# Dividing the 1152 tokens of a TensorE unit into 256, 512 and 384 columns, all 24 products of one width in a row

## The chip, the cores and the metric

The kernel runs on one core of one Trainium2 chip. The metric is the device time of one execution in microseconds (us); smaller is better. A run's time is the median of three executions; a profile is taken of one further execution.

## What is computed

The reference is one inference step of one layer of a streaming encoder trunk, for 1024 tokens of a first chunk and 8 x 16 tokens of later chunks, 1152 tokens in all, with 1024 channels. Cut to what matters here:

```python
xn = rms_norm(x, g_mix_pre)
q, k, v, o, ig, fg, glu, xq, gates = jnp.split(xn @ w_in, IN_SPLITS, axis=-1)
...
mixed = (jax.nn.sigmoid(gates[..., 0:D_MODEL]) * (y_ml @ w_branch[0])
         + jax.nn.sigmoid(gates[..., D_MODEL:2 * D_MODEL]) * (y_cv @ w_branch[1])
         + jax.nn.sigmoid(gates[..., 2 * D_MODEL:]) * (y_xa @ w_branch[2]))
x = x + rms_norm(mixed @ w_out, g_mix_post)
fa, fb = jnp.split(rms_norm(x, g_ffn_pre) @ w_ffn_in, 2, axis=-1)
x = x + rms_norm((jax.nn.silu(fa) * fb) @ w_ffn_out, g_ffn_post)
```

`xn @ w_in` has 80 column tiles of 128 plus 8 gate columns, each branch projection 8, `@ w_ffn_in` 44 (two for each of 22 hidden tiles), `@ w_ffn_out` 22 row tiles. Keys and values of 256 memory tokens come from a separate product.

## The kernel before, in words

All five engines run one program by hand-written semaphores, in four phases: norm and memory keys/values, projection, then the three branches (convolution, mLSTM, cross-attention, each ending in its own projection) and the feed-forward part.

**A unit.** Weights arrive in tiles of 1024 x 128 (`w_raw`, four buffers). ScalarE rounds a tile to `w_hi` (`split_hi`, line 249), GpSimd stores what is left in `w_lo` (`split_lo`, line 253); two pairs of buffers. Tokens are split the same way into `A_hi` and `A_lo`, channels on the partitions, 1152 tokens along the free axis (k is the tile of 128 channels). A unit multiplies one weight tile with all tokens: for each of 8 values of k the three products w_hi A_hi, w_hi A_lo and w_lo A_hi, 24 in all, for each of three thirds of 384 tokens (`TC`). `product` (line 255) has k and the three pairs outside and the thirds inside, so that three matmuls in a row have the same stationary tile and go to three PSUM banks, columns 0 to 383 of each. Every matmul has its own weight load. Even units write banks 0 to 2, odd ones banks 3 to 5 (`banks`, line 742). The last matmul of a unit raises `w_used`; then another engine evacuates the three banks in one instruction (`thirds`, line 595, gives its other operand the same three pieces).

**Who uses units.** `pe_proj` runs 80 (a semaphore keeps a unit behind the evacuation of the one two before it; ScalarE evacuates, line 677, and stores to DRAM) and, ahead of them, one product of the same kind for the gate columns (`wif_hi`, `wif_lo`). `pe_branch` runs 8 for each branch; VectorE evacuates (lines 1028 and 1040). In the first unit of the first branch, the thirds of tokens come one by one from the LayerNorm, so this unit is already run third by third, with a wait before each: VectorE splits thirds 0 and 2 (line 935), GpSimd third 1 (line 930). `in_unit` (line 1928) holds the same nest for 44 feed-forward units; even units give the first half of a hidden tile, odd ones the second, evacuated by ScalarE (line 2022) and VectorE (lines 2141 and 2145). Its first two units are run in two parts, the thirds (0, 1) first and third 2 later, as the last of the 9 token tiles is ready late (`n_lo` counts split tiles).

**What else runs on TensorE.** `product` also makes the memory keys and values in the first phase, with one output of 256 columns: 24 products in a row into one bank. The output products of the feed-forward part (`out_part`, line 1968) are 512 columns wide, in chunks of 3 or 4 hidden tiles, six chunks; after a chunk of `in_unit` runs comes its `out_part`, then the next chunk.

Of the kernel before, what the change touches and what calls it, by code (L numbers as in the profile page):

```python
# [25 lines left out]
P = 128  # L26
# [7 lines left out]
TC = NTOK // 3  # L34
H, DH = 4, 256
# [50 lines left out]
def hybrid_step(nc, a, o):  # L86
    ctx = ExitStack()
    with ctx:
# [167 lines left out]
        def product(outs, wh, wl, mh, ml, kt, start=True, stop=True):  # L256

            for k in range(kt):
                for n, (w, m) in enumerate(((wh, mh), (wh, ml), (wl, mh))):
                    for c, out in enumerate(outs):  # L260
                        last = nc.tensor.matmul(out, w[:, k], m(k, c), start=start and k == 0 and n == 0,  # L261
                                                stop=stop and k == kt - 1 and n == 2)
# [332 lines left out]
        def thirds(t):  # L595
            return t.rearrange("p (c n) -> p c n", c=3)
# [71 lines left out]
        def act_proj(act):  # L668
            def lap(i, func, scale, between=()):
                for s in range(RAW):  # L670
# [6 lines left out]
                    nc.scalar.activation(thirds(stage[:, s % 2]), PS[:, 3 * (s % 2):3 * (s % 2) + 3, 0:TC], func,  # L677
# [58 lines left out]
        def a_hi(k, c):  # L736
            return A_hi[:, k, TC * c:TC * (c + 1)]

        def a_lo(k, c):
            return A_lo[:, k, TC * c:TC * (c + 1)]  # L740

        def banks(b):
            return [PS[:, 3 * b + c, 0:TC] for c in range(3)]
# [60 lines left out]
        def dve_proj(dve):  # L804
# [12 lines left out]
            steps.mark(nc.vector.tensor_scalar(thirds(g_i[:]), PS[0:H, 3:6, 0:TC], g_bias[0:H, 0:1], None, ALU.add))  # L817
            nc.vector.tensor_scalar(thirds(g_f[:]), PS[32:32 + H, 3:6, 0:TC], g_bias[32:32 + H, 0:1], None, ALU.add).then_inc(gate_read, 1)
# [200 lines left out]
        def dve_branch(dve, n, between=None):  # L1019
            def body(i):  # L1020
                for s in range(RAW):
# [4 lines left out]
                    if not isinstance(J, int) or J > 1:  # L1026
                        dve.wait_ge(part_stored[s % 2], 16 * (2 * lap + s // 2))
                    nc.vector.scalar_tensor_tensor(out=thirds(part_out[:, s % 2]), in0=thirds(gate_in[:, s % 2]), scalar=1.0,
                                                   in1=PS[:, 3 * (s % 2):3 * (s % 2) + 3, 0:TC], op0=ALU.add,
# [6 lines left out]
            def merge(k):  # L1036
# [3 lines left out]
                nc.vector.scalar_tensor_tensor(out=thirds(gate2[:, b]), in0=thirds(gate2[:, b]), scalar=1.0,  # L1040
                                               in1=PS[:, 3 * b:3 * b + 3, 0:TC], op0=ALU.add, op1=ALU.mult).then_inc(part_mul, 1)
# [859 lines left out]
        def pe_ffn(pe):  # L1901
# [26 lines left out]
            def in_unit(u, thirds_, end):  # L1928
                pe.wait_ge(w_lo_done, IN_JOB[u] + 1)
                pe.wait_ge(n_lo, 3 * thirds_[-1] + 3)  # L1930
# [11 lines left out]
                for k in range(KT):  # L1942
                    for n, (w_, m_) in enumerate(((w_hi, A_hi), (w_hi, A_lo), (w_lo, A_hi))):
                        for c in thirds_:
# [366 lines left out]
```

## Time and profile before

| | us |
|---|---|
| median of three runs | 2778.04 |
| lowest and highest run | 2777.82, 2778.24 |
| the profiled execution | 2779.18 |
| its span, first to last instruction | 2777.4 |
| TensorE busy, in matmuls | 2652.0 (95% of the span) |
| TensorE busy, in weight loads | 2530.1 (91%) |

The profile's numbers come from one execution. Busy time of an engine counts the time in which at least one of its instructions runs; matmuls overlap in the pipeline, so a duration of one (some 335 ns for 384 columns) is longer than the distance between the starts of two. The timeline merges neighbouring instructions of one kind into one row: its first number is the start of the first, its second the length from there to the end of the last, and "x3" says that there are three. The granted clock (PEclk) is a share of TensorE's full clock of 2.4 GHz; 0.50 is 1.2 GHz. "Idle before" is time in which an engine had nothing running, with what ended it behind the arrow.

### The profile page before, as it was taken

Reading aid. Unit: us, or ns where it says so; the run is one execution under the profiler, and the core shown is the slowest. Engines: PE = TensorE matmul, PEld = TensorE weight load, DVE = VectorE, ACT = ScalarE, POOL = GpSimd, SP = SyncE. Lnnn points to the kernel's source line nnn. Section 1 sums busy time; section 2 is a strip of 40 time slices with the busy share of each in tenths; the row PEclk is TensorE's granted clock in tenths of the full one; section 3 lists DMA queues with packets and bytes.
Section 4 is the critical chain, followed back from the end, with each engine's and each line's share of the span. In section 5 each row is a group of like instructions: output and inputs, shape, how many; then the busy total and the mean of one; then the engine's idle time right before and its main releaser. Section 6 shows DMA issues by size and latency. Waiting matters only on the chain.

```text
span 2777.4 us, 37366 instructions
## 1 busy us (share of the span) xinstructions
PE 2652.0 (95%) x15080; PEld 2530.1 (91%) x15080; DVE 1079.7 (39%) x1312; ACT 624.9 (23%) x912; POOL 648.7 (23%) x332
## 2 busy tenths in 40 slices
PE   5899999999999999898998987999999999999998
PEld 5799999999999999897887985988999998989897
DVE  3320099999963222205653343345111211010115
ACT  3331111111112332204431042034201111101021
POOL 5411122222211111212201121140313231413131
PEclk9999999999999999999999998999999999999999
DMA  6423333333343323253565554442211110202013
GB/s 181 147 81 97 98 117 128 122 114 106 123 157 102 97 80 106 90 178 89 137 193 173 205 183 165 138 139 90 61 38 54 39 54 23 69 18 66 17 37 137
DMA packets 286828, 294.96 MB, mean 106 GB/s; under 512 B 11386, under 2 KB 250322, under 8 KB 286704
## 3 DMA queue, kind: packets, MB, share of 16 engines
q1 hardware_dynamic: 272888, 244.11, 28.4%
q10 hardware_dynamic: 13824, 49.29, 4.4%
q8 instruction: 75, 1.23, 0.2%
q14 instruction: 41, 0.34, 0.0%
HBM read 208.27 MB, written 85.55 MB: 106 GB/s over the span
## 4 chain that ended last, share of the span: by engine, by line
PE 50%; issue 38%; POOL 8%; DVE 2%; ACT 1%; DMA 1%; SPq 0%; POOLq 0%; DVEq 0%; ACTq 0%
PE PS L1945 20%; PE PS L261 11%; PE PS L1968 10%; POOL w_lo L253 7%; PE PS L1915 3%; PE PS L1519 1%; PE PS L1538 1%; PE PS L1206 1%; PE PS L1214 1%; PE PS L1172 1%; DVE x_T L536 0%; PE PS L1179 0%; DMA stage<-in_state_conv 0%; DVE y_T L1369 0%; PE PS L1167 0%
## 5 line engine op out<-in xcount | busy, mean ns | idle before, releaser
L261 PE MATMUL PS<-A_hi,w_hi 128*128 128x384 f32 x2496 | 574.0, 336 | 17.6 <-DVE A_lo L935 10.0
L261 PE MATMUL PS<-A_lo,w_hi 128*128 128x384 f32 x2496 | 571.6, 335 | 0.0
L261 PE MATMUL PS<-A_hi,w_lo 128*128 128x384 f32 x2496 | 571.5, 335 | 0.0
L253 POOL TENSOR_TENSOR w_lo<-w_raw,w_hi 128x1024 fp32r<-128x1024 f32 x120 | 304.7, 2542 | 1056.3 <-ACT w_hi L249 1056.3
L261 PEld LDWEIGHTS PS<-A_hi,w_hi 128*128 128x128 f32 x2496 | 447.2, 189 | 20.2 <-issue 17.1
L261 PEld LDWEIGHTS PS<-A_hi,w_lo 128*128 128x128 f32 x2496 | 447.2, 189 | 0.0
L261 PEld LDWEIGHTS PS<-A_lo,w_hi 128*128 128x128 f32 x2496 | 447.0, 189 | 0.0
L890 DVE SCALAR_TENSOR_TENSOR c_out<-ext,taps,c_out 128x1024 f32<-128x1024 f32 x480 | 424.1, 960 | 0.7 <-DVE c_out L890 0.7
L249 ACT CAST w_hi<-w_raw 128x1024 fp32r<-128x1024 f32 x120 | 126.3, 1052 | 1081.5 <-PE PS L261 1074.2
L1945 PE MATMUL PS<-A_hi,w_hi 128*128 128x384 f32 x1056 | 243.6, 336 | 2.8 <-POOL w_lo L1860 2.8
L1945 PE MATMUL PS<-A_lo,w_hi 128*128 128x384 f32 x1056 | 243.2, 335 | 0.0
L1945 PE MATMUL PS<-A_hi,w_lo 128*128 128x384 f32 x1056 | 243.1, 335 | 0.0
L1945 PEld LDWEIGHTS PS<-A_hi,w_hi 128*128 128x128 f32 x1056 | 189.3, 189 | 3.5 <-POOL w_lo L1860 3.1
L1945 PEld LDWEIGHTS PS<-A_lo,w_hi 128*128 128x128 f32 x1056 | 189.3, 189 | 0.0
L1945 PEld LDWEIGHTS PS<-A_hi,w_lo 128*128 128x128 f32 x1056 | 189.3, 189 | 0.0
L1860 POOL TENSOR_TENSOR fo_lo<-w_raw,fo_hi 128x1024 fp32r<-128x1024 f32 x22 | 52.8, 2401 | 415.8 <-ACT fo_hi L1855 415.8
L1860 POOL TENSOR_TENSOR w_lo<-w_raw,w_hi 128x1024 fp32r<-128x1024 f32 x44 | 106.1, 2412 | 151.6 <-ACT w_hi L1855 151.6
L2141 DVE SCALAR_TENSOR_TENSOR vb<-vb,PS 128x1152 f32<-128x1152 f32 x22 | 29.8, 1355 | 275.6 <-ACT vb L2022 275.6
L1968 PE MATMUL PS<-fo_hi,G_hi 128*128 128x512 f32 x396 | 122.8, 391 | 0.0
L1968 PE MATMUL PS<-fo_lo,G_hi 128*128 128x512 f32 x396 | 122.1, 389 | 0.0
L1968 PE MATMUL PS<-fo_hi,G_lo 128*128 128x512 f32 x396 | 122.0, 389 | 0.0
L2152 DVE TENSOR_TENSOR Y_tok<-Y_tok,PS 128x1024 f32<-128x1024 f32 x45 | 55.0, 1221 | 153.6 <-PE PS L1968 153.0
(293 smaller groups left out, 2675.2 us busy)
## 6 DMA issues: line engine op xcount, KB each, us to landing
proj_d<-stage ACTq DMA_DIRECT2D x80, 576.0 KB, 2.7
w_raw<-in_w_in SPq DMA_DIRECT2D x80, 512.0 KB, 4.1
w_raw<-in_w_ffn_in SPq DMA_DIRECT2D x44, 512.0 KB, 3.9
w_raw<-in_w_branch SPq DMA_DIRECT2D x24, 512.0 KB, 4.3
w_raw<-in_w_ffn_out SPq DMA_DIRECT2D x22, 512.0 KB, 3.5
glu<-proj_d SPq DMA_DIRECT2D x16, 576.0 KB, 6.0
gate_in<-proj_d SPq DMA_DIRECT2D x16, 576.0 KB, 6.4
part_d<-part_out SPq DMA_DIRECT2D x16, 576.0 KB, 4.7
```

What stands on the lines that cost most here:

```text
L249: nc.scalar.copy(w_hi[:, s % SPLIT, 0:kt], w_raw[:, s, 0:kt]).then_inc(w_hi_done, 1)
L253: nc.gpsimd.tensor_tensor(w_lo[:, s % SPLIT, 0:kt], w_raw[:, s, 0:kt], w_hi[:, s % SPLIT, 0:kt].bitcast(F32), ALU.subtract).then_inc(w_lo_ ...
L261: last = nc.tensor.matmul(out, w[:, k], m(k, c), start=start and k == 0 and n == 0, stop=stop and k == kt - 1 and n == 2)
L890: steps.mark(nc.vector.scalar_tensor_tensor(out=c, in0=src, scalar=tap_scalar(w, k), in1=c, op0=ALU.mult, op1=ALU.add))
L1172: last = nc.tensor.matmul(PS[:, 0, P * h:P * (h + 1)], k_in[:, b, 2 * h + z], q_in[:, b, 2 * h + z], start=z == 0, stop=z == 1)
L1206: last = nc.tensor.matmul(PS[:, 4 + h, 0:E1], q_in[:, b, 2 * h + z], C_T[:, h, z], start=z == 0, stop=z == 1)
L1860: nc.gpsimd.tensor_tensor(l_, job_raw(n), h_.bitcast(F32), ALU.subtract).then_inc(w_lo_done, 1)
L1915: last = nc.tensor.matmul(PS[:, b + z], m_, w_[:, k, 512 * z:512 * (z + 1)], start=k == 0 and n == 0, stop=k == KT - 1 and n == 2)
L1945: last = nc.tensor.matmul(PS[:, 3 * (u % 2) + c, 0:TC], w_[:, u % 2, k], m_[:, k, TC * c:TC * (c + 1)], start=k == 0 and n == 0, stop=k == ...
L1968: last = nc.tensor.matmul(PS[:, b + z], g_[:, k, P * t:P * (t + 1)], w_[:, k, 512 * z:512 * (z + 1)], start=k == 0 and n == 0, stop=k == C ...
L2141: nc.vector.scalar_tensor_tensor(out=thirds(vb[:]), in0=thirds(vb[:]), scalar=1.0, in1=PS[:, 0:3, 0:TC], op0=ALU.add, op1=ALU.mult).then_i ...
L2152: nc.vector.tensor_tensor(Y_tok[:, t], Y_tok[:, t], pair(fo_banks(t)), ALU.add).then_inc(y_acc, 1)
```

## The change

Every unit's tokens are divided at `CUTS` = 0, 256, 768, 1152 and no longer in equal thirds, so its pieces are 256, 512 and 384 columns wide. In PSUM the 1152 columns now lie without gaps: they start at column 256 of the unit's first bank, fill the second and end at column 383 of the third, so that each piece has one bank. `product` and `in_unit` have the pieces outermost: all 24 products of 256 columns, then the 24 of 512, then the 24 of 384. Each matmul still has its own weight load, and the count of instructions is the same. Evacuations read the 1152 columns as one stretch. The wait for token tiles in `in_unit` is worked out from `CUTS`. The one-output products (memory keys and values) keep their order. The first unit of the first branch keeps its waits, but its pieces are now the new ones: the first needs only third 0 of the LayerNorm's tokens, the second needs thirds 0 and 1, the last is third 2.

The diff, with lines that follow from these left out:

```diff
--- before.py
+++ after.py
+CUTS = (0, 256, 768, NTOK)
...
         def product(outs, wh, wl, mh, ml, kt, start=True, stop=True):
-            for k in range(kt):
-                for n, (w, m) in enumerate(((wh, mh), (wh, ml), (wl, mh))):
-                    for c, out in enumerate(outs):
+            for c, out in enumerate(outs):
+                for k in range(kt):
+                    for n, (w, m) in enumerate(((wh, mh), (wh, ml), (wl, mh))):
                         last = nc.tensor.matmul(out, w[:, k], m(k, c), start=start and k == 0 and n == 0,
...
-        def thirds(t):
-            return t.rearrange("p (c n) -> p c n", c=3)
+        PS_cols = PS[:].rearrange("p b c -> p (b c)")
+
+        def wide(b):
+
+            return PS_cols[:, 1536 * b + 256:1536 * b + 256 + NTOK]
...
-                    nc.scalar.activation(thirds(stage[:, s % 2]), PS[:, 3 * (s % 2):3 * (s % 2) + 3, 0:TC], func,
+                    nc.scalar.activation(stage[:, s % 2], wide(s % 2), func,
...
         def a_hi(k, c):
-            return A_hi[:, k, TC * c:TC * (c + 1)]
+            return A_hi[:, k, CUTS[c]:CUTS[c + 1]]
         def a_lo(k, c):
-            return A_lo[:, k, TC * c:TC * (c + 1)]
+            return A_lo[:, k, CUTS[c]:CUTS[c + 1]]
         def banks(b):
-            return [PS[:, 3 * b + c, 0:TC] for c in range(3)]
+            return [wide(b)[:, CUTS[c]:CUTS[c + 1]] for c in range(3)]
...
-            steps.mark(nc.vector.tensor_scalar(thirds(g_i[:]), PS[0:H, 3:6, 0:TC], g_bias[0:H, 0:1], None, ALU.add))
-            nc.vector.tensor_scalar(thirds(g_f[:]), PS[32:32 + H, 3:6, 0:TC], g_bias[32:32 + H, 0:1], None, ALU.add).then_inc(gate_read, 1)
+            steps.mark(nc.vector.tensor_scalar(g_i[:], wide(1)[0:H], g_bias[0:H, 0:1], None, ALU.add))
+            nc.vector.tensor_scalar(g_f[:], wide(1)[32:32 + H], g_bias[32:32 + H, 0:1], None, ALU.add).then_inc(gate_read, 1)
...
-                    nc.vector.scalar_tensor_tensor(out=thirds(part_out[:, s % 2]), in0=thirds(gate_in[:, s % 2]), scalar=1.0,
-                                                   in1=PS[:, 3 * (s % 2):3 * (s % 2) + 3, 0:TC], op0=ALU.add,
+                    nc.vector.scalar_tensor_tensor(out=part_out[:, s % 2], in0=gate_in[:, s % 2], scalar=1.0,
+                                                   in1=wide(s % 2), op0=ALU.add,
...
-                nc.vector.scalar_tensor_tensor(out=thirds(gate2[:, b]), in0=thirds(gate2[:, b]), scalar=1.0,
-                                               in1=PS[:, 3 * b:3 * b + 3, 0:TC], op0=ALU.add, op1=ALU.mult).then_inc(part_mul, 1)
+                nc.vector.scalar_tensor_tensor(out=gate2[:, b], in0=gate2[:, b], scalar=1.0,
+                                               in1=wide(b), op0=ALU.add, op1=ALU.mult).then_inc(part_mul, 1)
...
-            def in_unit(u, thirds_, end):
+            def in_unit(u, cuts, end):
                 pe.wait_ge(w_lo_done, IN_JOB[u] + 1)
-                pe.wait_ge(n_lo, 3 * thirds_[-1] + 3)
+                pe.wait_ge(n_lo, CUTS[cuts[-1] + 1] // P)
...
-                for k in range(KT):
-                    for n, (w_, m_) in enumerate(((w_hi, A_hi), (w_hi, A_lo), (w_lo, A_hi))):
-                        for c in thirds_:
-                            last = nc.tensor.matmul(PS[:, 3 * (u % 2) + c, 0:TC], w_[:, u % 2, k], m_[:, k, TC * c:TC * (c + 1)],
+                for c in cuts:
+                    for k in range(KT):
+                        for n, (w_, m_) in enumerate(((w_hi, A_hi), (w_hi, A_lo), (w_lo, A_hi))):
+                            last = nc.tensor.matmul(banks(u % 2)[c], w_[:, u % 2, k], m_[:, k, CUTS[c]:CUTS[c + 1]],
...
-                nc.scalar.activation(thirds(vb[:]), PS[:, 0:3, 0:TC], ACT.Tanh, scale=0.5).then_inc(f_th, 1)
+                nc.scalar.activation(vb[:], wide(0), ACT.Tanh, scale=0.5).then_inc(f_th, 1)
...
-                    nc.vector.scalar_tensor_tensor(out=thirds(vb[:]), in0=thirds(vb[:]), scalar=1.0, in1=PS[:, 0:3, 0:TC], op0=ALU.add,
+                    nc.vector.scalar_tensor_tensor(out=vb[:], in0=vb[:], scalar=1.0, in1=wide(0), op0=ALU.add,
-                    nc.vector.scalar_tensor_tensor(out=thirds(vb[:]), in0=thirds(vb[:]), scalar=0.5, in1=PS[:, 3:6, 0:TC], op0=ALU.mult,
+                    nc.vector.scalar_tensor_tensor(out=vb[:], in0=vb[:], scalar=0.5, in1=wide(1), op0=ALU.mult,
```

## Rows read from the trace of the kernel before

**Rows 1.** Page, busy time of each engine: us (share of the span) xinstructions.

```profile
PE 2652.0 (95%) x15080; PEld 2530.1 (91%) x15080; DVE 1079.7 (39%) x1312; ACT 624.9 (23%) x912; POOL 648.7 (23%) x332
```

**Rows 2.** Chain of waits, its longest pieces: start us, length us, what.

```profile
1149.97 102.85 PE PS L261 x576
...
2481.65 99.86 PE PS L1945 x576
```

**Rows 3.** Page, costliest groups: line engine op xcount | busy, mean | idle.

```profile
L261 PE MATMUL PS<-A_hi,w_hi 128*128 128x384 f32 x2496 | 574.0, 336 | 17.6 <-DVE A_lo L935 10.0
...
L253 POOL TENSOR_TENSOR w_lo<-w_raw,w_hi 128x1024 fp32r<-128x1024 f32 x120 | 304.7, 2542 | 1056.3 <-ACT w_hi L249 1056.3
...
L249 ACT CAST w_hi<-w_raw 128x1024 fp32r<-128x1024 f32 x120 | 126.3, 1052 | 1081.5 <-PE PS L261 1074.2
L1945 PE MATMUL PS<-A_hi,w_hi 128*128 128x384 f32 x1056 | 243.6, 336 | 2.8 <-POOL w_lo L1860 2.8
```

**Rows 4.** Timeline, TensorE, projection: start us, length us, what; then windows.

```profile
600.07 0.68 PE L261 MATMUL PS<-A_hi,w_hi 128*128 128x384 f32 x3
...
609.43 0.68 PE L261 MATMUL PS<-A_hi,w_hi 128*128 128x384 f32 x3
...
core 0: us, PE busy (x) PEld busy (x) DVE busy (x) ACT busy (x) POOL busy (x), PEclk, DMA share, GB/s
131.20:1142.30 1011.10, 1007.26 (x5807) 1004.20 (x5805) 549.43 (x588) 216.33 (x207) 208.44 (x80) 1.00 0.32 107
```

**Rows 5.** Timeline, TensorE, 512 columns after 384 in the feed-forward stage.

```profile
2718.00 0.63 PE L1968 MATMUL PS<-fo_hi,G_hi 128*128 128x512 f32 x2
...
2719.85 0.62 PE L1968 MATMUL PS<-fo_lo,G_hi 128*128 128x512 f32 x2
...
2720.76 0.62 PE L1968 MATMUL PS<-fo_hi,G_hi 128*128 128x512 f32 x2
...
2722.12 0.62 PE L1968 MATMUL PS<-fo_hi,G_hi 128*128 128x512 f32 x2
```

**Rows 6.** Timeline, TensorE, memory keys and values, 256 columns.

```profile
58.01 0.28 PE L261 MATMUL PS<-mem_lo,w_hi 128*128 128x256 f32 x1
...
60.62 0.28 PE L261 MATMUL PS<-mem_hi,w_lo 128*128 128x256 f32 x1
...
86.48 0.28 PE L261 MATMUL PS<-mem_lo,w_hi 128*128 128x256 f32 x1
...
88.95 0.28 PE L261 MATMUL PS<-mem_lo,w_hi 128*128 128x256 f32 x1
```

**Rows 7.** Timeline, TensorE, 384 columns after 512 in the feed-forward stage.

```profile
2630.61 0.69 PE L1945 MATMUL PS<-A_hi,w_hi 128*128 128x384 f32 x3
...
2632.20 0.68 PE L1945 MATMUL PS<-A_hi,w_hi 128*128 128x384 f32 x3
```

**Rows 8.** Timeline, evacuations: ScalarE in the projection, VectorE in the feed-forward stage.

```profile
609.02 1.12 ACT L677 ACTIVATE stage<-PS 128x1152 f32<-128x1152 f32 x1
...
2718.19 1.35 DVE L2145 SCALAR_TENSOR_TENSOR vb<-vb,PS 128x1152 f32<-128x1152 f32 x1 [9.89 <-PE PS L1945]
```

**Rows 9.** First branch, first unit: windows (as in rows 4), then timeline by engine.

```profile
1149.90:1155.90 6.00, 5.93 (x19) 5.96 (x20) 4.16 (x1) 1.81 (x1) 6.00 (x1) 0.50 0.52 175
...
1149.97 0.66 PE L261 MATMUL PS<-A_hi,w_hi 128*128 128x384 f32 x1 [9.98 <-DVE A_lo L935]
...
1156.96 0.33 PE L261 MATMUL PS<-A_hi,w_hi 128*128 128x384 f32 x1
...
1149.13 7.41 POOL L930 TENSOR_TENSOR A_lo<-cT,A_hi 128x3072 fp32r<-128x3072 f32 x1 [5.59 <-ACT A_hi L926]
...
1151.74 8.02 DVE L935 TENSOR_TENSOR A_lo<-cT,A_hi 128x3072 fp32r<-128x3072 f32 x1 [1.87 <-ACT A_hi L926]
```

**Rows 10.** Timeline, TensorE, the gate weights' product.

```profile
121.81 0.69 PE L261 MATMUL PS<-A_hi,wif_hi 128*128 128x384 f32 x3
...
130.83 0.69 PE L261 MATMUL PS<-A_hi,wif_lo 128*128 128x384 f32 x3
```

## The prediction

> **What bounds the kernel now.** I read the busy times first. TensorE is busy 95% of the span and its weight loads 91%, while VectorE stands at 39% and ScalarE and GpSimd at 23% each [rows 1]. A busy TensorE is not yet a proof, so the chain of waits came next: its longest pieces are unbroken runs of the products that the change touches, 99.86 us for eight units of the feed-forward stage and 102.85 us for the eight units of the first branch [rows 2]. The groups of instructions give the amount: 2496 x 3 products at line 261 and 1056 x 3 at line 1945, all 384 columns wide, one weight load each [rows 3]. 2496 is 24 for each of 104 units (80 of the projection, 24 of the branches), and 1056 is 24 for each of 44; with the gate weights' own product there are 149 units of 72 products. The other engines' work for a unit hides: splitting one weight tile costs ScalarE 1.05 us and GpSimd 2.5 us, and both idle for over 1000 us waiting for TensorE or for each other [rows 3]. So the time is the pace of TensorE's products, and the question is a small one: how long 72 products of 384 columns take beside 24 of 256, 24 of 512 and 24 of 384. The columns are the same 1152.
>
> The durations of single products overlap and can't be added. What adds up is the distance between starts, in the timeline of TensorE. From 600.07 to 609.43 us lie 18 groups of three products: 9.36 us, so 0.520 us a group and 173.3 ns a product [rows 4]. The clock granted over the projection stage is 1.00 [rows 4], the 2.4 GHz level, at which 384 columns alone would be 160 ns; a product costs 13.3 ns more than its columns.
>
> **The change, part by part.**
>
> *The widths.* All three new widths have rows, none of them in a mix. 512 columns, settled: from 2720.76 to 2722.12 us six products, 226.7 ns each [rows 5], again 13.3 ns over the columns. 384 columns: 173.3 ns. 256 columns in rows of 24 into one bank, the very order that the change brings: 22 products from 58.01 to 60.62 us make 118.6 ns, 21 from 86.48 to 88.95 us make 117.6 ns [rows 6]. I take the middle, 118.1 ns. One product of each width is then 518.1 ns against 520.0 ns: 1.9 ns x 24 = 46 ns a unit saved (34 to 58 ns by the two rows).
>
> Both wide widths show the same 13.3 ns over their columns [rows 4, 5]. The Trainium skill, "TensorE: Matmul & The Clock Gate", section "Back-to-back issue gap", has the same form, N/2.4 plus a fixed 2.5 ns at the full clock; by it any three widths that sum to 1152 cost 480 + 7.5 ns, nothing is saved and nothing lost. The fixed part here is five times the page's, and the 256-column rows lie below a fixed 13.3 ns (that would be 120.0 ns).
>
> *The changes of width.* Before, a unit has one width and the next unit the same; after, the width changes three times in every unit. Two of the three have rows. Where 512 columns follow 384, the first twelve products take from 2718.00 to 2720.76 us, 2.76 us, where six settled pairs of 0.4533 us are 2.72: 40 ns lost, most of it in the first eight, which take 1.85 us (231 ns each) [rows 5]. Where 384 follow 512, the first nine take from 2630.61 to 2632.20 us, 1.59 us against three groups of 0.520, 1.56 us: 30 ns lost [rows 7]. Six places of the feed-forward stage go from 384 to 512 and five come back. For 256 after 384 no row exists: bounds are 0, as the rows of 256 columns show no drift within the run, and 30 ns, the step from 512 down to 384. I take 0, since the 256-column rows are the nearest: they follow 128-column transposes, another change of width. So a unit loses 70 ns and saves 46: **24 ns slower**, and between 12 ns slower (the better row of 256) and 70 (the worse, with 30 ns for the third change).
>
> *One bank in a row.* Before, three banks take turns; after, 24 products accumulate into one. The 256-column rows already do that and cost no more than others [rows 6], and there a product has the least time before the next one needs its sums. I cost it at nothing.
>
> *The evacuations.* The same 1152 values leave PSUM, in one stretch and no longer in three. ScalarE's takes 1.12 us now, VectorE's in the feed-forward stage 1.35 us [rows 8]. They start when the last product of a unit ends, as before, and a unit's banks are wanted again a whole unit later, 12.5 us after; with that cover gone (the last unit of a stage) a tenth of a microsecond either way, which I leave at nothing.
>
> *The waits.* In the first feed-forward units the wait for split tokens asks for 6 and 9 tiles before and after alike, as 768 columns come first in both. One wait does move: the first unit of the first branch takes its tokens as they leave the LayerNorm, by thirds. It starts at 1149.97 us, at a granted clock of 0.50 (1.2 GHz), where 384 columns take 0.32 us; the second third comes from GpSimd, 1149.13 + 7.41 = 1156.54 us, and the second run of 24 starts at 1156.96 us [rows 9], so it does not wait. After the change 24 products of 256 columns take, as an estimate, 24 x 0.32 x 256/384 = 5.1 us and end near 1155.2; TensorE stands until about 1156.6, because the 512 columns still need that second third. Then 24 x 0.2267 + 0.04 and 24 x 0.1733 + 0.03 us follow: the end comes at 1166.3 instead of 1156.96 + 48 x 0.1733 = 1165.3 us. That unit loses **1.0 us**. The last third, on VectorE, is there at 1159.76 us [rows 9], early enough. Behind the waiting TensorE nothing else is queued that others need before the unit's end.
>
> *The sum.* 148 x 24 ns + 1.0 us = 3.6 + 1.0 = 4.6 us slower. No cover takes it up: the units stand on the chain. The profiled execution took 2779.18 us for a span of 2777.4; the median of the runs is 2778.04, 1.1 us lower. The difference goes on the median: **2782.6 us**.
>
> **The rivals.**
>
> *B, no price at the changes of width (faster).* The losses at 2718.00 and 2630.61 us also stand where operands, stationary tiles and code change; perhaps width has nothing to do with them. Then a unit saves 46 ns: 148 x 46 = 6.8 us, less 0.9 us for the branch's first unit, 2772.1 us, and 2770.3 at 117.6 ns. Against it: the 512-column start looks the same each time.
>
> *C, the pace doesn't settle in 24 products (slower).* The gate weights' product has the same order and widths as a unit, yet its 17 groups from 121.81 to 130.83 us take 0.5306 us each, 176.9 ns a product, to the end [rows 10]. If 512 and 384 columns stay at 231.3 and 176.9 ns in each run of 24, a unit loses 24 x (4.6 + 3.6) = 197 ns and saves 46: 148 x 151 = 22.3 us and 1.0, 2801.3 us. It decides where settling needs more than 24 products; rows 5 and 7 settle within twelve, which speaks against it.
>
> *D, 256 columns at the fixed 13.3 ns (slower).* Coming from a settled run they could hold 120.0 ns: nothing saved, 70 ns lost, 10.4 + 1.0 us, 2789.4 us. The 256-column rows, which never hold one even pace, speak against it.
>
> *E, cost linear in columns (no change).* The fixed part stays the same for every width and a change of width is free: only the branch's first unit is left, 2778.9 us. This is the rule of the Trainium skill's "Back-to-back issue gap" with this trace's constant.
>
> **How the numbers follow.** A measurement of this kernel tells about 0.2% from no change, 5.6 us: faster is below 2772.4, slower above 2783.6 us. The forecast has 0.48, its own range 2780.8 (12 ns a unit) to 2789.4 (70 ns); 0.28 of it lies under the bound and 0.20 above. B 0.20, all faster. C 0.10 and D 0.12, slower. E 0.10, no change. So faster 0.20, same 0.38, slower 0.42. The range from 2770 to 2792 us leaves out C and the far end of B.
>
> **What would show it.** In the timeline of TensorE a unit should show 24 starts near 118 ns, then 24 of which the first eight or nine are some 231 ns and the rest 226.7, then 24 with some seven uneven ones before 173.3; a unit of the projection should take 12.50 us, not 12.48. If 226.7 stands from the first 512-column product on, B is right; if the last 512-column product still takes 231, C; an even 120.0 in the narrow run says D. The first branch should show a stop of over 1 us before its second run, ended by GpSimd. A sum far outside would mean that the 13.3 ns over the columns hang on something that these rows keep constant, such as three banks or three moving tiles in turn.

## The result and the profile after

The changed kernel takes 2783.66 us (median of 13 runs, 2781.14 to 2785.58), the kernel before 2777.82 us in the same comparison (13 runs, 2775.89 to 2778.75): a ratio of 1.0021, with a 95% interval of 1.0012 to 1.0029. It is slower by 5.8 us. The forecast was 2782.6 us, 4.6 us slower.

The busy times of the changed kernel, which answer to [rows 1]:

```profile
PE 2654.2 (95%) x15080; PEld 2388.7 (86%) x15080; DVE 1080.1 (39%) x1312; ACT 624.0 (22%) x912; POOL 647.7 (23%) x332
```

The counts are the same, and so is what bounds the kernel. The weight loads are busy for 141 us less than before while the kernel is slower: they were hidden, and nothing follows from their busy time. The chain of waits shows the price, in the pieces that answer to [rows 2] (start, length, what):

```profile
1158.74 97.56 PE PS L262 x552
...
2485.59 100.16 PE PS L1949 x576
```

Eight units of the feed-forward stage took 99.86 us and take 100.16, some 40 ns more for each. The first branch's piece has 552 instructions of one kind and no longer 576: 24 are missing, the first unit's row of 256 columns, because the chain is broken behind them. The timeline of TensorE shows one unit of the projection from start to start (start, length, what; the row of 384 columns is the end of the unit before):

```profile
403.77 0.33 PE L262 MATMUL PS<-A_hi,w_hi 128*128 128x384 f32 x1
...
404.84 0.33 PE L262 MATMUL PS<-A_hi,w_hi 128*128 128x384 f32 x1
...
407.96 0.28 PE L262 MATMUL PS<-A_hi,w_hi 128*128 128x256 f32 x1
...
408.79 0.28 PE L262 MATMUL PS<-A_lo,w_hi 128*128 128x256 f32 x1
...
410.83 0.40 PE L262 MATMUL PS<-A_hi,w_hi 128*128 128x512 f32 x1
...
411.99 0.39 PE L262 MATMUL PS<-A_hi,w_lo 128*128 128x512 f32 x1
...
416.30 0.33 PE L262 MATMUL PS<-A_hi,w_hi 128*128 128x384 f32 x1
```

Each row of 24 has an uneven beginning and an even rest. The first six products of 384 columns take 1.07 us (178 ns each), the other 18 take 3.12 us, 173.3 ns each. The first seven of 256 columns take 0.83 us (118.6 ns), the other 17 take 2.04 us, 120.0 ns each. The first five of 512 columns take 1.16 us (232 ns), the other 19 take 4.31 us, 226.8 ns each. In finer steps the three rows are 2867, 5468 and 4185 ns, against 2880, 5440 and 4160 at 13.3 ns over the columns: -13, +28 and +25 ns, 12.520 us a unit and not 12.480. The units of the feed-forward stage show the same three sums.

The first unit of the first branch, first in windows (busy time of each engine, then the granted clock, DMA share and GB/s), then in the timeline:

```profile
1152.00:1157.50 5.50, 5.41 (x24) 5.20 (x24) 3.64 (x1) 1.83 (x1) 5.50 (x1) 0.50 0.60 192
1157.50:1158.70 1.20, 0.05 (x1) 0.00 (x0) 1.20 (x1) 0.00 (x0) 1.18 (x1) 0.86 0.00 0
```

```profile
1151.25 7.43 POOL L934 TENSOR_TENSOR A_lo<-cT,A_hi 128x3072 fp32r<-128x3072 f32 x1 [5.58 <-ACT A_hi L930]
1152.09 0.55 PE L262 MATMUL PS<-A_hi,w_hi 128*128 128x256 f32 x1 [9.98 <-DVE A_lo L939]
...
1158.74 0.50 PE L262 MATMUL PS<-A_hi,w_hi 128*128 128x512 f32 x1 [1.19 <-POOL A_lo L934]
...
1168.68 1.35 DVE L1032 SCALAR_TENSOR_TENSOR part_out<-gate_in,PS 128x1152 f32<-128x1152 f32 x1 [6.78 <-PE PS L262]
```

The 24 narrow products run at the granted clock of 0.50, the 1.2 GHz level, and then TensorE stands for 1.19 us until GpSimd's third is there, as its row says in brackets. From its first product to its evacuation the unit takes 1168.68 - 1152.09 = 16.59 us. Before, that evacuation began at 1165.48:

```profile
1165.48 1.35 DVE L1028 SCALAR_TENSOR_TENSOR part_out<-gate_in,PS 128x1152 f32<-128x1152 f32 x1 [5.72 <-PE PS L261]
```

1165.48 less 1149.97 [rows 9] is 15.51 us, so the stop costs 1.1 us. The bill of the trace is 147 x 40 ns and 1.1 us, 7.0 us. The runs give 5.8, with an interval of 3.3 to 8.1 us, and the spans of the two profiled executions differ by 4.5 us. The rest lies in other stretches, which differ from one execution to the next (the changed kernel's own runs lie 4.4 us apart): from the last product of the first branch to the first of the second, for one, it is 240.4 us before, 242.4 after the change, and 239.8 in a later kernel that differs from the changed one in a single unit.

The gate weights' product, which answers to [rows 10], has turned round. Its 512-column row never settles (11 steps of 233.6 ns in the first pair of rows below), and its 384-column row, at 176.9 ns throughout before, runs at 173.3 ns (18 steps in 3.12 us, the second pair). Worked out from the allocations, the gate weights lie 320 bytes further on than the tokens, modulo 512, where a unit's weights and tokens lie at the same place; what that does is the subject of the last experiments.

```profile
121.66 0.40 PE L262 MATMUL PS<-A_hi,wif_lo 128*128 128x512 f32 x1
...
124.23 0.39 PE L262 MATMUL PS<-A_lo,wif_hi 128*128 128x512 f32 x1
...
126.97 0.34 PE L262 MATMUL PS<-A_hi,wif_lo 128*128 128x384 f32 x1
...
130.09 0.34 PE L262 MATMUL PS<-A_hi,wif_lo 128*128 128x384 f32 x1
```

### The profile page after: what moved, and what is told of

The parts are those of the page before. It is cut to its first block, busy times and chain, and to the rows that moved or that the text cites. A ratio compares the mean times of both kernels' runs of the same rounds, so it can differ in the third digit from the quotient of the medians.

```text
span 2781.9 us, 37366 instructions
## 1 busy us (share of the span) xinstructions
PE 2654.2 (95%) x15080; PEld 2388.7 (86%) x15080; DVE 1080.1 (39%) x1312; ACT 624.0 (22%) x912; POOL 647.7 (23%) x332
## 4 chain that ended last, share of the span: by engine, by line
PE 50%; issue 38%; POOL 8%; DVE 2%; ACT 1%; DMA 1%; SPq 0%; POOLq 0%; DVEq 0%; ACTq 0%
PE PS L1949 20%; PE PS L262 11%; PE PS L1972 10%; POOL w_lo L254 7%; PE PS L1919 3%; PE PS L1523 1%; PE PS L1542 1%; PE PS L1210 1%; PE PS L1218 1%; PE PS L1176 1%; DVE x_T L537 0%; PE PS L1183 0%; DMA stage<-in_state_conv 0%; DVE y_T L1373 0%; PE PS L1171 0%
## 5 line engine op out<-in xcount | busy, mean ns | idle before, releaser
L262 PE MATMUL PS<-A_hi,w_hi 128*128 128x256 f32 (+2 forms) x2496 | 844.2, 338 | 18.8 <-DVE A_lo L939 10.0
L262 PE MATMUL PS<-A_lo,w_hi 128*128 128x256 f32 (+2 forms) x2496 | 841.5, 337 | 0.0
L262 PE MATMUL PS<-A_hi,w_lo 128*128 128x256 f32 (+2 forms) x2496 | 840.8, 337 | 0.0
L262 PEld LDWEIGHTS PS<-A_hi,w_hi 128*128 128x128 f32 x2496 | 474.2, 190 | 54.9 <-issue 17.2
L262 PEld LDWEIGHTS PS<-A_lo,w_hi 128*128 128x128 f32 x2496 | 474.5, 190 | 33.5
L262 PEld LDWEIGHTS PS<-A_hi,w_lo 128*128 128x128 f32 x2496 | 474.3, 190 | 33.2
L1949 PE MATMUL PS<-A_hi,w_hi 128*128 128x256 f32 (+2 forms) x1056 | 355.1, 336 | 2.8 <-POOL w_lo L1864 2.8
L1949 PE MATMUL PS<-A_lo,w_hi 128*128 128x256 f32 (+2 forms) x1056 | 354.8, 336 | 0.0
L1949 PE MATMUL PS<-A_hi,w_lo 128*128 128x256 f32 (+2 forms) x1056 | 354.5, 336 | 0.0
L1949 PEld LDWEIGHTS PS<-A_hi,w_hi 128*128 128x128 f32 x1056 | 199.4, 189 | 17.5 <-POOL w_lo L1864 3.1
L1949 PEld LDWEIGHTS PS<-A_hi,w_lo 128*128 128x128 f32 x1056 | 199.4, 189 | 14.1
L1949 PEld LDWEIGHTS PS<-A_lo,w_hi 128*128 128x128 f32 x1056 | 199.5, 189 | 14.0
```

The source lines that it names most:

```text
L1949: last = nc.tensor.matmul(banks(u % 2)[c], w_[:, u % 2, k], m_[:, k, CUTS[c]:CUTS[c + 1]], start=k == 0 and n == 0, stop=k == KT - 1 and n ...
```

## The experiments

The theory after the result: the 40 ns of a unit are the price of changing the width (W), and 256 columns have no advantage once they have settled at 120.0 ns. Rivals: the new order of the work itself costs (O), or each change of width costs a fixed amount whichever widths meet. A second question was why the rows of 256 columns in the memory product [rows 6] had run at 118.1 ns.

### The order alone

The kernel before, its three thirds unchanged, with the thirds outermost in both nests:

```diff
-            for k in range(kt):
-                for n, (w, m) in enumerate(((wh, mh), (wh, ml), (wl, mh))):
-                    for c, out in enumerate(outs):
+            for c, out in enumerate(outs):
+                for k in range(kt):
+                    for n, (w, m) in enumerate(((wh, mh), (wh, ml), (wl, mh))):
...
-                for k in range(KT):
-                    for n, (w_, m_) in enumerate(((w_hi, A_hi), (w_hi, A_lo), (w_lo, A_hi))):
-                        for c in thirds_:
+                for c in thirds_:
+                    for k in range(KT):
+                        for n, (w_, m_) in enumerate(((w_hi, A_hi), (w_hi, A_lo), (w_lo, A_hi))):
```

> The order alone: equal thirds of 384 columns and the evacuations of before, but all 24 products of one third in a row, so one PSUM bank takes 24 products one after the other. Theory W (the loss lies in the changes of width, some 28 ns where 512 columns begin and 25 ns where 384 follow them): no width changes here, so every product keeps 173.3 ns, a unit 12.48 us, and the time is that of before, 2777.8 us within 2. Rival O (one bank in a row, or a new moving tile at each product, is what costs): the unit takes 12.52 us as in the changed kernel, 2783.7 us.

It took 2777.08 us against 2777.00 (ratio 1.0000, 0.9991 to 1.0009). Its timeline has 24 steps in 4.16 us, 173.3 ns each, from the start of one row into one bank to the start of the next:

```profile
402.84 0.33 PE L261 MATMUL PS<-A_hi,w_hi 128*128 128x384 f32 x1
...
407.00 0.33 PE L261 MATMUL PS<-A_hi,w_hi 128*128 128x384 f32 x1
```

24 products into one bank in a row, and the same stationary tile loaded again later, cost nothing. O falls; what is left of the change is the widths.

### The widths alone

The changed kernel with its nests turned back, so that 256, 512 and 384 columns alternate:

```diff
-            for c, out in enumerate(outs):
-                for k in range(kt):
-                    for n, (w, m) in enumerate(((wh, mh), (wh, ml), (wl, mh))):
+            for k in range(kt):
+                for n, (w, m) in enumerate(((wh, mh), (wh, ml), (wl, mh))):
+                    for c, out in enumerate(outs):
...
-                for c in cuts:
-                    for k in range(KT):
-                        for n, (w_, m_) in enumerate(((w_hi, A_hi), (w_hi, A_lo), (w_lo, A_hi))):
+                for k in range(KT):
+                    for n, (w_, m_) in enumerate(((w_hi, A_hi), (w_hi, A_lo), (w_lo, A_hi))):
+                        for c in cuts:
```

> The widths alone: 256, 512 and 384 columns in one PSUM stretch, but the three widths in turn as before the change, so the width changes at every product. Theory W1 (a change of width throws the pace out of its settled state for some eight products, so here it never settles): unsettled paces as seen elsewhere, some 118, 233 and 177 ns, 528 ns a group of three, a unit 12.68 us, about 2808 us. W2 (each change has its own fixed price of 13 ns on average): 72 changes a unit, 0.96 us a unit, about 2920 us. Rival L (cost linear in columns, the loss of the change is elsewhere): 520 ns a group, 12.48 us a unit, 2779 us.

2808.8 us against 2777.0 (1.0117, 1.0102 to 1.0133). The timeline puts three products of the three widths into one row and names the first's shape:

```profile
405.06 0.69 PE L262 MATMUL PS<-A_hi,w_hi 128*128 128x256 f32 x3
405.59 0.70 PE L262 MATMUL PS<-A_lo,w_hi 128*128 128x256 f32 x3
406.13 0.68 PE L262 MATMUL PS<-A_hi,w_lo 128*128 128x256 f32 x3
406.65 0.69 PE L262 MATMUL PS<-A_hi,w_hi 128*128 128x256 f32 x3
...
409.82 0.69 PE L262 MATMUL PS<-A_hi,w_hi 128*128 128x256 f32 x3
```

Nine groups take 409.82 - 405.06 = 4.76 us, 0.529 us each and not 0.520: nothing settles, and a unit takes 12.69 us. So the widths cost 0.21 us a unit when they alternate, and putting 24 of one width in a row takes that down to 0.04: the second half of the change pays back most of what the first half costs. Rival C had such unsettled paces, 231.3 and 176.9 ns, from the gate rows. By the starts of single products in the projection, the mix holds 233.9 ns for 512 columns, 174.2 for 384 and 120.8 for 256: the sum that W1 expected, and the kind of C, but not their single sizes.

### Which width follows which

Order 256, 384, 512 in every unit:

```diff
-            for c, out in enumerate(outs):
+            for c, out in sorted(enumerate(outs), key=lambda x: (0, 2, 1)[x[0]]):
...
-                in_unit(u, (0, 1, 2), True)
+                in_unit(u, (0, 2, 1), True)
```

> The changed kernel with the widths of a full unit in the order 256, 384, 512: the same number of changes of width, but upward twice and down once from 512 to 256. Theory W: the change from 384 to 512 costs 40 ns as at the six such places of before, the other two are unknown, between 0 and 30 ns each less 13 ns for the quick first products of 256 columns: a unit 12.51 to 12.57 us, 2782 to 2791 us. Rival O (order of banks costs, not widths): exactly as the changed kernel, 2783.7 us with 12.52 us a unit.

And odd units in the opposite order, so that two neighbouring units change the width four times and not six:

```diff
-            product(outs, w_hi[:, s % SPLIT], w_lo[:, s % SPLIT], mh, ml, kt, start, stop).then_inc(w_used, 1)
+            product(outs, w_hi[:, s % SPLIT], w_lo[:, s % SPLIT], mh, ml, kt, start, stop, s % 2 == 1).then_inc(w_used, 1)
...
-                in_unit(u, (0, 1, 2), True)
+                in_unit(u, (2, 1, 0) if u % 2 else (0, 1, 2), True)
```

> The changed kernel with the order turned round in odd units (384, 512, 256 after 256, 512, 384), so that a unit begins with the width with which the one before it ended: four changes of width in two units where the changed kernel has six. Theory W, by the prices seen: 28 + 25 for the even unit, 40 for 384 to 512 and 0 to 30 for 512 to 256 in the odd one, less 13 once: 40 to 55 ns a unit, 2783 to 2786 us, no better. W2 (every change has the same price, 13 ns): 27 ns a unit, 2782 us. Rival O (order of banks): as the changed kernel, 2783.7 us.

The first took 2781.49 us (ratio 1.0019, 1.0010 to 1.0029), the second 2783.87 (1.0022, 1.0012 to 1.0032), both against 2777.0. The first one's rows, from start to start in its timeline:

```profile
402.51 0.39 PE L262 MATMUL PS<-A_hi,w_hi 128*128 128x512 f32 x1
...
408.00 0.28 PE L262 MATMUL PS<-A_hi,w_hi 128*128 128x256 f32 x1
...
410.87 0.34 PE L262 MATMUL PS<-A_hi,w_hi 128*128 128x384 f32 x1
...
415.03 0.39 PE L262 MATMUL PS<-A_hi,w_hi 128*128 128x512 f32 x1
```

512 columns after 384 take 5.48 us (+41 ns over the settled pace), 256 after 512 2.873 us (-7), 384 after 256 4.166 (+6): again 40 ns a unit, now nearly all at one place. In the second kernel two units take 25046 ns, 43 ns too many for each: 512 columns after 384 +40 once more, 512 after 256 +27, 384 after 512 +26, and the 48 products of 256 columns -7. So the price goes by the pair of widths that meet. A fixed price for each change, with a third fewer of them, would have brought about 2782 us; here that can't be told from 2783.87 by the time alone, and the timeline decides.

### The first branch alone

The changed kernel, with the first unit of the first branch as it was, three thirds of 384 columns:

```diff
-                                product([banks(0)[c]], w_hi[:, 0], w_lo[:, 0], lambda k, _: a_hi(k, c), lambda k, _: a_lo(k, c), KT)
+                                product([PS[:, c, 0:TC]], w_hi[:, 0], w_lo[:, 0], lambda k, _: A_hi[:, k, TC * c:TC * (c + 1)], lambda k, _: A_lo[:, k, TC * c:TC * (c + 1)], KT)
```

> The changed kernel with the first unit of the first branch as before (thirds of 384 columns in columns 0 to 383 of three banks, evacuated in three pieces). The price of 1.0 us put on that unit, if it is the wait of the 512 columns for GpSimd's third: the stop of 1.2 us before the second run is gone and the unit's evacuation starts 15.5 us after the unit's start, as before the change, where it is 16.6 us in the changed kernel. If the stop has another cause it stays. Everything else as in the changed kernel, so about 1 us less than 2783.7 us, which a single time can't show.

One time of 2778.12 us can't show 1 us; the timeline can:

```profile
1151.09 0.66 PE L262 MATMUL PS<-A_hi,w_hi 128*128 128x384 f32 x1 [9.97 <-DVE A_lo L939]
...
1157.78 0.19 PEld L262 LDWEIGHTS PS<-A_hi,w_hi 128*128 128x128 f32 x1 [0.34 <-POOL A_lo L934]
...
1166.41 1.35 DVE L1035 SCALAR_TENSOR_TENSOR part_out<-gate_in,PS 128x1152 f32<-128x1152 f32 x1 [5.47 <-PE PS L262]
```

The stop of 1.19 us is gone; the weight load of the second run still waits 0.34 us for GpSimd. The unit takes 1166.41 - 1151.09 = 15.32 us, not 16.59, so the price of that wait is shown. The time lies 5.5 us below the changed kernel's median where about 1 us was expected. By the traces, 1.3 us of it lie in the first branch, 1.0 before the first unit of the projection and 2.6 between the first and the second branch, and in the last two stretches both kernels do the same work; one time shows no more.

### Why the memory rows were faster: the tiles' place

The memory product has the widths and the order of the change, yet its rows ran at 117 to 119 ns on the mean, never even. One difference is where the tiles lie. Worked out from the allocations, tokens and split weights of a unit both begin at 448 bytes modulo 512 in a partition; the memory tokens lie 96 bytes below that. (Modulo 512 is my way of counting; no run tests that period.) Two kernels move the memory tiles alone, to 0 and to 64 bytes below the weights:

```diff
+        mem_pad = sb("mem_pad", [P, 24], F32, s_norm)
```

> The kernel before the change, with 96 bytes put ahead of the split memory tokens (the moving tiles of the 256-column rows on which the forecast rested), so that their address in a partition, modulo 512, is that of the weights and of the tokens of the units; before it lies 32 bytes past a multiple of 64. Theory A (the address decides whether the pace settles): the rows of 24 now settle at 120.0 ns after some eight products, as in the changed kernel. Rival S (the stage decides: short runs behind transposes, other engines' work): they stay at 117 to 119 ns in a pattern of five, as before. The time changes by under 1 us either way.

```diff
+        mem_pad = sb("mem_pad", [P, 8], F32, s_norm)
```

> The same with 32 bytes: the memory tokens then begin at a multiple of 64 bytes, but at another place modulo 512 than the weights. Theory A64 (a multiple of 64 is enough): settled at 120.0 ns after some eight products. Theory A512 (the place beside the weights counts): 117 to 119 ns as before. Rival S: 117 to 119 ns too, in this run and in the one with 96 bytes.

Their times, 2775.65 and 2776.34 us in one run each beside 2777.53 for the kernel before, say nothing: the memory product is too small. Their timelines do. With the tiles at 0 bytes, 17 steps from 64.03 to 66.07 us take 2.04 us, an even 120.0 ns:

```profile
64.03 0.28 PE L262 MATMUL PS<-mem_hi,w_hi 128*128 128x256 f32 x1
...
66.07 0.28 PE L262 MATMUL PS<-mem_hi,w_lo 128*128 128x256 f32 x1
```

With 64 bytes, 12 steps from 64.61 to 65.97 us take 1.36 us, 113.3 ns, and so do most of its rows; two of the fifteen stay at 117.7 ns:

```profile
64.61 0.28 PE L262 MATMUL PS<-mem_lo,w_hi 128*128 128x256 f32 x1
...
65.97 0.28 PE L262 MATMUL PS<-mem_lo,w_hi 128*128 128x256 f32 x1
```

At the units' place the memory rows run at the units' pace. None of the theories had 113.3 ns for the second kernel: it is a miss for all, and it shows a pace of 6.7 ns over the columns, half of what any settled row had before.

Next, the kernel before with tokens, weights and what follows them all 32 bytes further on, the places relative to each other unchanged:

```diff
-        align = sb("align", [P, 8])
+        align = sb("align", [P, 16])
...
-        A_BASE, O_GATE, O_Y = 1984, 108480, 117696
+        A_BASE, O_GATE, O_Y = 1984 + 32, 108480 + 32, 117696 + 32
```

> The kernel before the change with tokens, weights and everything behind them moved by 32 bytes, so that moving and stationary tiles of the units start 32 bytes past a multiple of 64, at the same place beside each other. Theory A64: no unit settles, 384 columns stay at about 177 ns as in the gate weights' product, 12.73 us a unit, 37 us more, 2814 us. Theory A512 or rival S: nothing changes, 2777 us.

2777.63 us against 2777.53 (0.9999, 0.9989 to 1.0009), and 12.48 us a unit: moving both by 32 bytes changes nothing (A64 is a miss), so what moved the memory rows is the place of one tile against the other.

### The weights' place in the units

In the kernel before, the split weights were moved against the tokens. A pad ahead of them and a step between the two buffers of a pair set the place, in values of 4 bytes; first 128 bytes in even and 192 in odd units. (That is modulo 256: in this kernel and the next, the pad and the steps put `w_lo` another 256 bytes on.)

```diff
-        w_hi, w_lo = sb("w_hi", [P, SPLIT, KT, P], F32R), sb("w_lo", [P, SPLIT, KT, P], F32R)
+        W_SHIFT, W_STEP, W_GAP = 32, 16, 32
...
+        w_hi, w_lo = two("w_hi", W_SHIFT), two("w_lo", W_GAP)
```

> The kernel before the change (thirds of 384 columns, thirds innermost), with nothing but the addresses of the split weights changed: even units' weights lie 128 bytes and odd units' 192 bytes further against the tokens, modulo 256, than before (0 for both). Theory C (the weight load's reads and the moving tile's reads meet in SBUF, and where they meet is set by the difference of their addresses; the settled 13.3 ns over the columns at difference 0, the 6.7 ns of the 256-column rows at -64, would be two such meetings and one): even or odd units, or both, settle at another pace than 173.3 ns, at 166.7 or 180 ns, steps of 6.7 ns, which is 0.48 us a unit. Rival N (the 6.7 ns belongs to 256 columns or to that stage alone): every unit keeps 173.3 ns and 12.48 us, 2777 us.

One time of 2790.12 us beside 2778.08. An even unit, the first 72 products below, takes 168.39 - 155.72 = 12.67 us and repeats 175, 181, 176, 174, 174 ns to its end; the odd one behind it takes 180.87 - 168.39 = 12.48 and settles:

```profile
155.72 0.34 PE L268 MATMUL PS<-A_hi,w_hi 128*128 128x384 f32 x1
...
168.39 0.33 PE L268 MATMUL PS<-A_hi,w_hi 128*128 128x384 f32 x1
...
180.87 0.34 PE L268 MATMUL PS<-A_hi,w_hi 128*128 128x384 f32 x1
```

74 even units x 0.19 us are 14 us, and 12 were measured. That the place of the weights acts on wide products too is right; the sizes expected were not.

With 32 and 96 bytes (`W_SHIFT, W_STEP, W_GAP = 8, 16, 32`):

> The same with the weights 32 bytes (even units) and 96 bytes (odd units) further against the tokens: the two differences that are no multiple of 64. The memory tokens' rows before had such a difference (-96) and ran at 117 to 119 ns without settling. Theory C: units run unsettled, 384 columns at 172 to 178 ns in a pattern, a unit between 12.4 and 12.8 us. Rival N: 173.3 ns and 12.48 us, 2777 us.

Nothing moved in the units: 173.3 ns and 12.480 us from the second unit on, as rival N had it; theory C missed. The single time of 2773.72 us beside 2778.08 lies 0.7 us under the lowest that the kernel before showed in this study (2774.39); it was not repeated, so no gain is shown.

Last, 64 bytes (`W_SHIFT, W_STEP, W_GAP = 16, 0, 0`), the place at which the memory rows ran at 113.3 ns, in the kernel before and in the changed one:

> The kernel before (three equal thirds, order unchanged), with the four buffers of split weights 64 bytes further on, so that the tokens lie 64 bytes below the weights modulo 512 in every unit: the relative place at which the memory keys and values, 256 columns wide, ran at 113.3 ns a product. Theory K (the place sets the settled pace, for every width): 384 columns settle at 166.7 ns, a unit takes 24 x 3 x 0.1667 = 12.00 us and not 12.48, 149 units save 71 us, about 2707 us. Theory K256 (the place only matters to a product as narrow as 256 columns): 173.3 ns, 12.48 us, about 2778 us. Theory U (another place only unsettles wide products, as 128 and 192 bytes did in the even units of an earlier run): 12.6 us or more a unit, 2790 us or more.

> The changed kernel (256, 512 and 384 columns, each in a row of 24) with the same 64 bytes ahead of the split weights. Theory K: 256 columns settle at 113.3, 512 at 220.0, 384 at 166.7 ns; a unit takes 12.00 us and some 0.04 for the changes, 12.04 us instead of 12.52, and the kernel about 2712 us. Theory K256: the row of 256 columns takes 24 x 0.1133 = 2.72 us instead of 2.87, a unit 12.37, 148 x 0.15 = 22 us saved, about 2761 us: the step on which my prediction went wrong (256 columns) would be set by the place alone, and the change would be faster than the kernel before. Theory U: the rows settle later or not at all, 2790 us or more. If the 256-column row stays at 120.0 ns, place is not what told the memory rows and the units apart.

The kernel before became slower: 2793.9 us against 2776.57 (1.0068, 1.0045 to 1.0091). Its 384 columns do not run at one pace. For 56 units of the projection they hold a pattern around 174.7 ns, between 170 and 178, and 72 steps take 412.43 - 399.85 = 12.58 us; one unit runs at 176.7 ns; in the last 23 units, from 853.85 us on, they are settled at 173.3 ns, 904.72 - 892.24 = 12.48 us; in the three branches they are back at 12.58; and in the feed-forward stage they take 2025.71 - 2012.99 = 12.72 us, 176.7 ns:

```profile
399.85 0.68 PE L268 MATMUL PS<-A_hi,w_hi 128*128 128x384 f32 x3
...
412.43 0.69 PE L268 MATMUL PS<-A_hi,w_hi 128*128 128x384 f32 x3
...
853.50 0.81 PE L800 MATMUL PS<-ln_sum,mean_mat 128*128 128x384 f32 x2
853.85 0.98 PE L268 MATMUL PS<-A_hi,w_hi 128*128 128x384 f32 x3
...
892.24 0.68 PE L268 MATMUL PS<-A_hi,w_hi 128*128 128x384 f32 x3
...
904.72 0.68 PE L268 MATMUL PS<-A_hi,w_hi 128*128 128x384 f32 x3
...
2012.99 0.69 PE L1952 MATMUL PS<-A_hi,w_hi 128*128 128x384 f32 x3
...
2025.71 0.69 PE L1952 MATMUL PS<-A_hi,w_hi 128*128 128x384 f32 x3
```

So three paces of one form of product exist at one place, in one execution. Each change falls where something else came between two units: TensorE's other products and a stop ahead of the 57th unit, two products of line 800 ahead of the 58th (shown), the ends of the stages. As an estimate from these paces, 80 units at +0.10 us and 44 at +0.24 make some 19 us; the medians differ by 17. Theory U had the time, 2790 us or more, though not a pace that changes; K and K256 missed. The five runs of this kernel lie 18 us apart, those of the kernel before 4: the paces may fall out differently in each execution, but only one was profiled, so that is not shown.

The changed kernel took 2786.76 us (1.0033, 1.0021 to 1.0044). A unit of its projection, then one of its feed-forward stage:

```profile
407.75 0.28 PE L269 MATMUL PS<-A_hi,w_hi 128*128 128x256 f32 x1
...
408.10 0.28 PE L269 MATMUL PS<-A_hi,w_hi 128*128 128x256 f32 x1
...
410.48 0.39 PE L269 MATMUL PS<-A_hi,w_hi 128*128 128x512 f32 x1
...
416.07 0.34 PE L269 MATMUL PS<-A_hi,w_hi 128*128 128x384 f32 x1
...
2200.47 0.28 PE L1956 MATMUL PS<-A_hi,w_hi 128*128 128x256 f32 x1
...
2203.30 0.39 PE L1956 MATMUL PS<-A_hi,w_hi 128*128 128x512 f32 x1
...
2208.90 0.34 PE L1956 MATMUL PS<-A_hi,w_hi 128*128 128x384 f32 x1
...
2213.14 0.28 PE L1956 MATMUL PS<-A_hi,w_hi 128*128 128x256 f32 x1
```

In the projection 21 products of 256 columns take 410.48 - 408.10 = 2.38 us, 113.3 ns each, as in the memory rows at that place; but the 512 columns never settle (5.59 us, 233 ns each), and 384 stay at 173.4 ns, so the unit takes 12.48 us, what it takes in the kernel before. In the feed-forward stage the same buffers at the same place run at 2.83, 5.60 and 4.24 us (117.8, 233.3 and 176.7 ns), 12.67 us a unit; the branches show that too. 65 units of 0.187 us are 12 us, and 10 were measured. K256 was right about the narrow row of the projection, and its time of 2761 us was a miss, since the 512 columns lose there what the 256 gain; K was wrong about the other widths. So with the place the paces change that a row can take, but the place does not say which one it takes: here, as in the memory rows and in the kernel before at that place, there is more than one. The projection's three paces came back in all its full units although the width changes three times in each; they gave way to the other three after the stage's end, where TensorE stands for 10 us ahead of the first branch. What chooses between them stays open.

No kernel of these beat the kernel before by more than its runs scatter. Narrower pieces alone, all at the 113.3 ns that 256 columns can have, were not tried.

## Why the prediction came out right, and where it was wrong

**The bound.** Right. TensorE's products are the chain before and after, and a unit's difference goes into the time nearly one for one: 147 units of +40 ns and the first branch's 1.1 us make 7.0 us, inside the runs' interval of 3.3 to 8.1.

**The changes of width.** Right in kind, a third too large in size. I took 40 ns for 512 columns after 384 and 30 ns for 384 after 512 from the feed-forward stage [rows 5, 7]. In the units 512 follows 256 and costs 28 ns, and 384 after 512 costs 25. The reversed order has 512 after 384, and there it is 41 ns, just what rows 5 say: the row was right, but for another neighbour than the one it was used for. The third change, taken at nothing, costs nothing: in the first products after it 13 ns are gained (7 where 256 columns follow 512), which are the 13 ns of the next paragraph.

**The 256 columns.** This step failed: "256 columns in rows of 24 into one bank, the very order that the change brings", at 118.1 ns. Measured are 2867 ns for 24, most of them at 120.0, so 13 ns are saved and not 46. The memory rows had the change's order and width but not its place: with the memory tokens where a unit's tokens lie against the weights, they run at 120.0 ns, and with a unit's weights moved to another place the unit's row runs at 113.3. What I took for a property of the width hung on the tiles' addresses too. Rival D had the settled pace, with a chance of 0.12. I had even seen the sign, rows "which never hold one even pace", and read it as evidence against D; an uneven row had not settled, and so it was the poorest one to take a pace from.

**The sum.** 70 - 46 = 24 ns were forecast for a unit and 53 - 13 = 40 measured; with the first branch 4.6 us forecast, 7.0 by the trace and 5.8 by the runs. The two errors partly cancel: changes priced 17 ns too high, the saving 33 ns too high. That the total came so near is in part luck. One bound was also added up wrongly: 70 ns and 30 for the third change, less 34 for the worse row, are 66 ns a unit and not 70, so the upper end was 2788.8 us and not 2789.4.

**One bank in a row, evacuations.** Costed at nothing. The order alone came out at a ratio of 1.0000, and VectorE's evacuation takes 1.35 us in one stretch as in three (rows at 1165.48 and 1168.68 us).

**The first branch's first unit.** Right: 1.0 us forecast, 1.1 measured, ended by GpSimd as said, and gone where that unit is put back.

**The other rivals.** B falls: in the same code and with the same stationary tiles, rows of one width have no uneven starts and rows of three widths have them. C falls for the units' rows of 24 at their own place, which settle within nine products. But 512 columns held some 234 ns for good in the alternating widths and in the gate weights' product, and 233 ns in rows of 24 with the weights 64 bytes on. The gate rows on which C rested [rows 10] had another place too: theirs is 64 bytes modulo 256. E had the settled paces right: 120.0, 226.7 and 173.3 ns are 520.0, what three times 173.3 ns make, and it missed only the price of the changes. The Trainium skill's rule behind E ("TensorE: Matmul & The Clock Gate", section "Back-to-back issue gap") gives the gap of a single product as N/2.4 and one fixed part at the full clock. For streams of a weight load and a product each, which these are, the same section gives measured gaps instead, about 131 ns at 512 columns; no run here shows that: settled, 512 columns took 226.7 ns. The trace agrees with the form of the formula at the units' own place, with 13.3 ns for the page's 2.5, and disagrees elsewhere: 64 bytes away the fixed part was 6.7 ns for 256 columns, 13.3 for 384 and 20 for 512 (which alternates between 231 and 236 ns) in one and the same unit.

## What to carry to other kernels

When a kernel's products run back to back, measure start to start and ask whether a row has settled: a pace from an uneven row is not carried to tiles that lie elsewhere. Weights and tokens at the same place modulo 512 gave the same settled pace in every stage here; 64 bytes apart they did not. If pieces must differ in width, run many of one width in a row and look at which widths meet (here 6 ns for 384 after 256, 41 ns for 512 after 384); equal pieces remove the price. When pieces are recut, recount which producer each piece now waits for, since a piece that straddles two producers waits for the later one.

## What was unexpected in the hardware

- The pace of one form of product depends on where the moving tile lies against the stationary one in a partition. 256 columns: 120.0 ns with both at the same place modulo 512 bytes, 117 to 119 ns on the mean and uneven with the tokens 96 bytes lower, 113.3 or 117.7 ns with 64. 384 columns: 173.3 ns settled at 0 bytes; the same at 32, 96 and 192, and 176.0 ns in a pattern that never settles at 128 (these four counted modulo 256, in one execution each); 173.3, 174.7 or 176.7 ns at 64. Moving everything by 32 bytes changes nothing.
- At one place there can be more than one pace, each held over many units: 113.3, 233 and 173.4 ns for the three widths in the projection, 117.8, 233.3 and 176.7 in the feed-forward stage of the same kernel. They changed only where TensorE stood or other products came between two units, and not at every such place.
- With both tiles at the same place, rows of 24 need up to nine products to settle, and how many goes by the width before. What in the chip does this, no run here shows.
